# FFN one's second half: who issues the weight-sum transfers, ring depths, and the order of the tail

**Profiler page.** One profiled execution on the slowest core, in us unless ns is written; L12 is line 12 of the kernel. 1 busy time (PEld: TensorE's weight loads), 2 busy tenths in 40 slices (PEclk: granted clock), 3 DMA queues, 4 the chain that ended last, 5 costly groups with the idle time before them and its releaser, 6 DMA issues. The chain is left out here.

```text
span 1448.4 us, 17384 instructions; the slowest of 8 cores (1431.3 to 1448.4 us)
## 1 busy us (share of the span) xinstructions
PE 1284.8 (89%) x6418; PEld 1071.8 (74%) x6418; DVE 948.4 (65%) x1376; ACT 569.6 (39%) x867; POOL 195.8 (14%) x256
## 2 busy tenths in 40 slices
PE   3896999989989999988989999798889888886996
PEld 1375878878878878877767888687767767776785
DVE  1887678678678678687455569577642316636885
ACT  3472322222322322322444555344543335536673
POOL 0031212112122112112100113222021001000000
PEclk9998999999999999999999999999989998978899
DMA  9524576566666666566877666565220000326692
GB/s 265 180 87 123 183 226 195 176 191 198 192 203 200 208 211 209 178 210 178 256 229 236 191 189 183 179 194 186 80 95 1 1 15 0 117 87 246 221 341 77
DMA packets 132804, 243.98 MB, mean 168 GB/s; under 512 B 11120, under 2 KB 69872, under 8 KB 129776
## 3 DMA queue, kind: packets, MB, share of 16 engines
q1 hardware_dynamic: 132720, 242.86, 53.2%
HBM read 204.81 MB, written 38.01 MB: 168 GB/s over the span
## 5 line engine op out<-in xcount | busy, mean ns | idle before, releaser
L61 PE MATMUL bank<-b_hi,s_hi 128*128 128x512 f32 x620 | 246.3, 397 | 9.0 <-DVE s_lo L715 8.4
L62 PE MATMUL bank<-b_lo,s_hi 128*128 128x512 f32 x620 | 243.1, 392 | 0.0
L63 PE MATMUL bank<-b_hi,s_lo 128*128 128x512 f32 x620 | 242.3, 391 | 0.0
L356 DVE CUSTOM_DVE_ANT_0 ada_w<-ada_w,cond_context 128x1024 f32<-128x1024 f32 x80 | 100.1, 1251 | 86.9 <-DMA ada_w<-in_w_ada 86.3
L61 PEld LDWEIGHTS bank<-b_hi,s_hi 128*128 128x128 f32 x620 | 117.6, 190 | 36.6 <-DVE s_lo L715 9.7
L61 PE MATMUL bank<-bc_hi,s_hi 128*128 128x256 f32 x352 | 105.5, 300 | 37.6 <-DVE v L979 36.5
L63 PEld LDWEIGHTS bank<-b_hi,s_lo 128*128 128x128 f32 x620 | 117.3, 189 | 24.9
L61 PE MATMUL bank<-yu_hi,yw_hi 128*128 128x512 f32 x308 | 123.2, 400 | 13.9 <-DVE yu_lo L1228 9.8
L62 PEld LDWEIGHTS bank<-b_lo,s_hi 128*128 128x128 f32 x620 | 117.6, 190 | 23.7 <-issue 1.1
L62 PE MATMUL bank<-yu_lo,yw_hi 128*128 128x512 f32 x308 | 121.7, 395 | 0.0
L63 PE MATMUL bank<-yu_hi,yw_lo 128*128 128x512 f32 x308 | 121.5, 395 | 0.0
(11 more groups left out here) (356 smaller groups left out, 2916.2 us busy)
## 6 DMA issues: line engine op xcount, KB each, us to landing
ada_w<-in_w_ada SPq DMA_DIRECT2D x80, 512.0 KB, 4.3
w_raw<-in_f_in SPq DMA_DIRECT2D x44, 512.0 KB, 6.3
g_raw<-in_f_in SPq DMA_DIRECT2D x11, 2048.0 KB, 14.3
yu_raw<-u_op SPq DMA_DIRECT2D x77, 256.0 KB, 3.5
w2s<-in_f_out SPq DMA_DIRECT2D x88, 128.0 KB, 3.7
w_s<-w2s SPq DMA_DIRECT2D x44, 256.0 KB, 4.2
u_op<-v SPq DMA_DIRECT2D x44, 256.0 KB, 4.4
yw_raw<-w_s SPq DMA_DIRECT2D x44, 256.0 KB, 3.1
```

The lines of the kernel that those rows point to most:

```text
L61: pe.matmul(acc, w[0], x[0], start=start, stop=False)
L62: pe.matmul(acc, w[0], x[1], start=False, stop=False)
L63: return pe.matmul(acc, w[1], x[0], start=False, stop=stop)
L356: dve.tensor_tensor_reduce(out=junk, in0=w, in1=by, scale=1.0, scalar=0.0, op0=ALU.mult, op1=ALU.add, accum_out=out).then_inc(ada_mul, 1)
```

**Timings so far.**

- times of 3 runs, us: 1539.69, 1451.45, 1549.23 (median 1539.69)
- profiled execution, us: 1450.27
- its span, slowest core (core 7), us: 1448.4 (all cores 1431.3 to 1448.4)
- PE busy: 1284.8 us, 89% of the span
- VectorE busy: 948.4 us, 65%
- ScalarE busy: 569.6 us, 39%
- GpSimd busy: 195.8 us, 14%
- granted TensorE clock, mean by core: 0.940 to 0.949

**Reference program.**

```python
def ffn_sublayer(x, g_pre, g_post, shift, scale, gate, w_in, w_out):
    h = modulate(rmsnorm(x, g_pre), shift, scale)
    a, b = jnp.split(h @ w_in, 2, axis=-1)
    y = (jax.nn.silu(a) * b) @ w_out
    return x + MACARON_WEIGHT * gate[:, None, :] * rmsnorm(y, g_post)

# per layer
h_lat = ffn_sublayer(h_lat, ..., ffn1_w_in, ffn1_w_out)
h_ctx = ffn_sublayer(h_ctx, ..., ffn1_w_in, ffn1_w_out)
a_lat = modulate(rmsnorm(h_lat, norm_pre[1]), m_lat[3], m_lat[4])
a_ctx = modulate(rmsnorm(h_ctx, norm_pre[1]), m_ctx[3], m_ctx[4])
y_lat, _ = token_mixing(a_lat, a_ctx, angles, p, False)
h_lat = h_lat + m_lat[5] * rmsnorm(y_lat, norm_post[1])
h_lat = ffn_sublayer(h_lat, ..., ffn2_w_in, ffn2_w_out)
```

**Change tried.** GpSimd issues the loads and stores of the 44 `w2s` pieces itself and starts them when its own program starts; SyncE's list no longer has them. The latent ring has 9 slots in place of 5 and the context ring 6 in place of 4. A latent slot's split is placed 4 steps ahead of its product and a context slot's 3 steps ahead, in place of 2, and the first loads of the ring are issued earlier in the first half's last round. The sums of squares of norm steps 0 to 2 are made by VectorE and those of steps 3 to 5 by TensorE; GpSimd makes none. The residual loads come in eight pieces each. The list behind the context steps is laid out anew: when the `ow`, `tm` and `ks` tiles are loaded and split, and how the projections are placed between the norms.

```diff
--- before.py
+++ after.py
@@ -154,8 +154,8 @@
...
         a_lo = [put(f"a_lo{c}", [P, DK, w], F32R, at=kb((56, 88, 112)[c])) for c, (_, w, _) in enumerate(CHUNKS)]
-        Y_RING, YC_RING = 5, 4
-        Y_AT, YC_AT = (104, 112, 120, 128, 136), (124, 134, 104, 114)
+        Y_RING, YC_RING = 9, 6
+        Y_AT, YC_AT = (72, 80, 88, 104, 96, 112, 120, 128, 136), (112, 72, 122, 132, 82, 92)
@@ -415,9 +415,9 @@
...
         def norm_bank(q, n):
-            return (0, 4, 0, 1, 0, 1)[n]
...
-        SUMMED = 4
+            return n % 2
...
+        SUMMED = 3
@@ -429,18 +429,18 @@
...
-        def norm_accumulate(pool, q, n, k):
+        def norm_accumulate(dve, q, n, k):
             w = CHUNKS[q.steps[n][1]][1]
-            pool.wait_ge(q.squared, n * DK + k + 1)
+            dve.wait_ge(q.squared, n * DK + k + 1)
             if k >= 2:
-                pool.wait_ge(q.summed, n * (DK - 1) + k - 1)
+                dve.wait_ge(q.summed, n * (DK - 1) + k - 1)
             acc = norm_sq(q, n, 0)[:, 0:w]
-            pool.tensor_tensor(acc, acc, norm_sq(q, n, k)[:, 0:w], ALU.add).then_inc(q.summed, 1)
+            dve.tensor_tensor(acc, acc, norm_sq(q, n, k)[:, 0:w], ALU.add).then_inc(q.summed, 1)
...
             if n < 4:
-                pe.wait_ge(u_s, U_ADDS + (13, 18, 25, 26)[n])
+                pe.wait_ge(u_s, U_ADDS + (13, 26, 25, 26)[n])
@@ -526,7 +526,7 @@
...
             again, loads = x_again[c]
-            eng.wait_ge(again, 16 * (loads + 1))
+            eng.wait_ge(again, 16 * (loads + DK))
@@ -851,32 +851,30 @@
...
-        def w2s_load(sp, i):
-            if i >= len(PIECES):
-                return
+        def w2s_load(pool, i):
...
             if i:
-                sp.wait_ge(w2s_out, 16 * i)
+                pool.wait_ge(w2s_out, 16 * i)
             for a in range(2):
-                sp.dma_start(w2s[:, a], f1_out[2 * p + a].rearrange("p (h m) -> p h m", h=2)[:, :, x * P:(x + 1) * P])\
+                pool.dma_start(w2s[:, a], f1_out[2 * p + a].rearrange("p (h m) -> p h m", h=2)[:, :, x * P:(x + 1) * P])\
...
-        def w2s_store(sp, i):
-            if i >= len(PIECES):
-                return
+        def w2s_store(pool, i):
             p, x = PIECES[i]
-            sp.wait_ge(w2s_done, i + 1)
-            sp.dma_start(w2_s[:, p, :, x * P:(x + 1) * P].rearrange("k p m -> p k m"),
-                         w2s[:, :, :, :].rearrange("p a h m -> p (a h) m")).then_inc(w2s_out, 16)
+            pool.wait_ge(w2s_done, i + 1)
+            pool.dma_start(w2_s[:, p, :, x * P:(x + 1) * P].rearrange("k p m -> p k m"),
+                           w2s[:, :, :, :].rearrange("p a h m -> p (a h) m")).then_inc(w2s_out, 16)
...
             for i in range(len(PIECES)):
+                w2s_load(pool, i)
...
                 pool.tensor_tensor(a12, a12, a11, ALU.subtract).then_inc(w2s_done, 1)
+                w2s_store(pool, i)
@@ -951,7 +949,7 @@
...
                     silu(n, 3, 7)
-            for s in range(2):
+            for s in range(Y_LEAD):
@@ -1081,60 +1079,59 @@
...
                     y_low(dve, 0)
+                    y_low(dve, 1)
...
                     u_turn(dve, n, 3)
-            y_low(dve, 1)
+            y_low(dve, 2)
             times_ctx(H - 1)
+            y_low(dve, 3)
...
             w1_load(sp, 2)
-            for i in range(2):
-                w2s_load(sp, i)
-                w2s_store(sp, i)
...
                 gate = n % 2 == 1
-                piece = 2 * n
...
-                w2s_load(sp, piece)
+                if n == H - 1:
+                    y_load(sp, 0)
...
                 unit_load(1)
-                w2s_store(sp, piece)
...
                     u_store(sp, n, 0)
+                if n == H - 1:
+                    y_load(sp, 1)
+                    y_load(sp, 2)
                 unit_load(2)
-                w2s_load(sp, piece + 1)
                 if n == H - 1:
-                    y_load(sp, 0)
+                    y_load(sp, 3)
...
                 if n == H - 1:
-                    y_load(sp, 1)
+                    y_load(sp, 4)
...
                     u_store(sp, n, 2)
-                w2s_store(sp, piece + 1)
-            y_load(sp, 2)
+            y_load(sp, 5)
             u_store(sp, H - 1, 3)
-            y_load(sp, 3)
+            y_load(sp, 6)
+            y_load(sp, 7)
             u_store(sp, H - 1, 4)
-            sp.wait_ge(ada_mul, ADA_A + len(UNITS))
-            sp.dma_start(rope[:, :], rope_wa).then_inc(rope_in, 16)
-            y_load(sp, 4)
...
+            y_load(sp, 8)
...
+        Y_LEAD, YC_LEAD = 4, 3
@@ -1163,33 +1160,45 @@
...
+        def yc_load(sp, s):
+            t = s - YL
+            if t >= 4:
+                y_read(sp, s - 4)
+            for dst, src in ((ycu_hi, uc_h), (ycu_lo, uc_l)):
+                sp.dma_start(dst[t % YC_RING][:, :].bitcast(F32), src[t]).then_inc(u_in[s % 4], 16)
...
                 rows_out(sp, 0, H // 2 - 1)
-            if s < 2:
-                sp.wait_ge(p_mm, steps_before(H - 1) + STEP_OF[4 + s] + 1)
-            elif s == 2:
+                sp.wait_ge(s_lo_s, entry(H - 1, 0))
+            elif s == 1:
+                sp.wait_ge(s_lo_s, entry(H, 0))
+            elif s == 3:
+                sp.wait_ge(p_mm, steps_before(H - 1) + STEP_OF[4] + 1)
+            elif s == 5:
+                sp.wait_ge(p_mm, steps_before(H - 1) + STEP_OF[5] + 1)
+            elif s == 6:
                 sp.wait_ge(p_mm, steps_before(H))
-            elif s == 3:
+            elif s == 7:
...
                 rows_out(sp, 1, H // 2)
-            elif s == 4:
+            elif s == 8:
...
                     rows_out(sp, b, H // 2)
-            elif s < YL:
-                y_read(sp, s - 5)
-            elif s < YL + YC_RING:
-                y_read(sp, (YL - 4, YL - 3, YL - 1, YL - 1)[s - YL])
-            else:
+            elif s >= YL + YC_RING:
                 y_read(sp, s - YC_RING)
+            elif s >= YL:
+                y_read(sp, (69, 73, 73, 73, 74, 76)[s - YL])
+            elif s >= Y_RING:
+                y_read(sp, s - Y_RING)
...
                 sp.dma_start(yc_raw[t % YC_RING][:, :], f1_out[t]).then_inc(w2_in[s % 4], 16)
-                for dst, src in ((ycu_hi, uc_h), (ycu_lo, uc_l)):
-                    sp.dma_start(dst[t % YC_RING][:, :].bitcast(F32), src[t]).then_inc(u_in[s % 4], 16)
+                if t < 4:
+                    yc_load(sp, s)
@@ -1273,8 +1282,6 @@
...
                     pe.wait_ge(u_s, U_ADDS + 16 + m + 2)
-                    if m == 0:
-                        pe.wait_ge(n2.rooted, 2)
@@ -1355,75 +1367,82 @@
...
                 at(61 + 3 * k // 2, ("sc", (0, k)))
-                at(62 + 3 * (k + 1) // 2 - (k == DK - 1), ("sq", (1, k)))
+                at((62, 64, 65, 67, 68, 70, 71, 72)[k], ("sq", (1, k)))
+                at(C + 1 + k // 3, ("sq", (2, k)))
+                at(C + 14 + k, ("sc", (2, k)))
+                if k < 6:
+                    at(C + 16 + k, ("sq", (3, k)))
+                if k < 5:
+                    at(C + 17 + k, ("ps", (3, k)))
             for k in range(DK + 2):
-                at(76 + k, ("sc", (1, k)))
-            for k in range(DK):
-                at(C + 1 + k // 2, ("sq", (2, k)))
-                at(C + 9 + k, ("sc", (2, k)))
-                at(C + 11 + k if k < DK - 1 else C + 17, ("sq", (3, k)))
-            for n, x in enumerate((60, 75, C + 7, C + 20)):
-                at(x, ("sum", n), ("root", n))
-            at(C + 11, *many("h", 0, 1))
-            at(C + 13, *many("hc", 0, 1))
-            at(C + 21, ("sc", (3, 0)))
+                at(C + 4 + k, ("sc", (1, k)))
+            for n, x, y in ((0, 58, 60), (1, 74, C + 2), (2, C + 4, C + 6)):
+                at(x, ("acc", n))
+                at(y, ("sum", n), ("root", n))
+            at(C + 7, *many("h", 0, 1))
+            at(C + 14, *many("hc", 0, 1))
+            at(C + 16, *many("owl", 0, 1))
+            at(C + 20, *many("ow", 0, 1))
...
             for s in range(NY):
-                if s + 2 < NY:
-                    order.append(("w", s + 2))
+                for x in range(NY):
+                    if x >= Y_LEAD and s == x - (Y_LEAD if x < YL else YC_LEAD):
+                        order.append(("w", x))
...
                 order += after[s]
+                for x in range(Y_RING, NY):
+                    if s == (x - Y_RING if x < YL else (71, 73, 73, 73, 74, 76)[x - YL] if x < YL + YC_RING else
+                             x - YC_RING):
+                        order.append(("ld", x))
+                if YL + 4 <= s + 4 < NY:
+                    order.append(("ldu", s + 4))
...
-            order += [("ev", b) for b in range(4, 8)]
-            order += many("tml", *range(4))
-            for k in range(DK):
-                order += [("sc", (3, 1 + k)), ("sq", (4, k))]
+            order += [("x", (2, k)) for k in range(DK)] + many("owl", 2, 3) + many("tml", *range(TM_IN))
```

(117 more changed lines are left out.)

**Outcome.** New time over old: 0.9602, so faster.

The changed kernel takes 1392.88 us (median of 4 runs, 1390.08 to 1393.68). Against the kernel before on the same chips the ratio is 0.9602, 95% interval 0.9573 to 0.9631: about 58 us, 4.0%.

A forecast was written before the change was run, and what follows sets the result against it. TensorE was taken as the bound, busy 1284.8 of 1448.4 us; 19 + 6 + 9 - 4 - 5 = 25 us of gain gave 1424 us, 8 times in 10 between 1396 and 1454.

The forecast's parts named there:

- a quarter of PE's 36.5 us: First half, PE's wait for VectorE's product v: without the pieces in SyncE's queue a quarter comes back, 9 us.
- forecast gain of 25 us: Whole kernel: the sum 19 + 6 + 9 - 4 - 5 = 25 us.
- 19 us of idle time: 680 to 1070 us: longer rings and earlier loads take away half of about 39 us of idle PE, 19 us.
- 6 us of low clock: 680 to 1070 us: with the idle time, some 6 us of low clock go too.
- the high DMA rates at the entry to the second half: Entry to the second half: idle PE and low clock were read as short rings, transfers reaching 289 and 313 GB/s there.
- 4 us in the opening: Opening: pieces starting at once beside its loads, where PE already waits 19.1 us for the first squares, cost 4 us.
- The 5 us for VectorE's new sums and new waits of the tail: Near the norms and in the tail: VectorE's 21 sums of about 0.7 us and waits from the new order cost 5 us.
- The feared case: Pieces at 19 us end near 840 us, step 22 due near 790; 50 us lost, 1475 us; slower over 2%: 0.11.

**Why the prediction had the direction right and the size wrong.**

**The main cause.** Most of the 58 us that the change won is in FFN one's first half, which shortened by 37.1 us. That came from one thing: the 44 weight-sum pieces (sums of blocks of w_out that GpSimd makes) no longer stand in SyncE's queue. With the issue of the pieces moved to GpSimd and started at once, and nothing else, the kernel took 0.9763 of its old time, about 34 us less; with GpSimd as issuer but SyncE still waiting for the pieces at the same places, it took 1.0033 of it, no gain. The path is: SyncE sits in a wait for a piece's store or sums (69.9 and 34.1 us of its queue's time between 100 and 680 us) and then issues the piece's transfers, the next load of adaLN weights (ada_w) behind them starts late, VectorE waits for it in the middle of its list (86.3 us, afterwards 33.5 us), its product v comes late, and PE stands still before the context product (36.5 us, afterwards 11.2 us). One such place in the kernel before, SyncE's queue (start us, duration us): it stands still from 418.7 to 422.3 us for the last piece's store, and ada_w follows at 424.65 us, while VectorE had finished with the one buffer of ada_w by 422.83 us. For that load VectorE then stands idle for 2.59 us, until 430.83 us.

```profile
418.23 0.46 SPq L869 DMA_DIRECT2D w_s<-w2s  x1
422.31 1.19 SPq L861 DMA_DIRECT2D w2s<-in_f_out  x2
423.54 0.59 SPq L826 DMA_DIRECT2D u_op<-v  x1
424.18 0.43 SPq L826 DMA_DIRECT2D u_op<-u_f  x1
424.65 0.45 SPq L328 DMA_DIRECT2D ada_w<-in_w_ada  x1
```

**The first half: mechanism right, size wrong.** The prediction named this path (ada_w late because its load stands in SyncE's queue behind waits for GpSimd, so VectorE and its product v are late), but expected only a quarter of PE's 36.5 us back, 9 us. The first half shortened by 37.1 us: the wait for v gave back 25.3 us, and the context products themselves 11.5 us. They were slow because they came right behind the waits: where PE had stood still for 5.43 us, until 420.54 us, the granted clock was 0.50 from 420.5 to 425.5 us, its level of 1.2 GHz, and a product of 128x256 took 0.41 us; from 425.6 us on the clock was 1.00, 2.4 GHz, where such a product takes 0.28 us. Before and after, PE's groups in the first half (busy us, mean ns | idle before):

```profile
L61 PE MATMUL bank<-bc_hi,s_hi 128*128 128x256 f32 x319 | 96.2, 302 | 37.6 <-DVE v L979 36.5 <-ACT v L902 1.1
L62 PE MATMUL bank<-bc_lo,s_hi 128*128 128x256 f32 x320 | 95.5, 298 | 0.0
L63 PE MATMUL bank<-bc_hi,s_lo 128*128 128x256 f32 x320 | 95.3, 298 | 0.0
```

```profile
L61 PE MATMUL bank<-bc_hi,s_hi 128*128 128x256 f32 x320 | 92.4, 289 | 11.3 <-DVE v L977 11.2
L63 PE MATMUL bank<-bc_hi,s_lo 128*128 128x256 f32 x320 | 91.6, 286 | 0.0
L62 PE MATMUL bank<-bc_lo,s_hi 128*128 128x256 f32 x320 | 91.5, 286 | 0.0
```

The three groups are 287.0 us busy before and 275.5 us after, while the granted clock of the stretch rose from 0.97 to 0.99. 25.3 and 11.5 make 36.8 of the 37.1 us. This mis-sized term, 9 us for 37, is 28 of the 33 us by which the forecast gain of 25 us fell short of 58. It is the step that failed. The quarter was a guess: no row stood behind it, and the term held nothing for the slower products behind a wait. SyncE's own waits stood in the trace of the kernel before and would have given the term a source. Its queue, 100 to 680 us (us in total, times, longest us):

```profile
SPq L328 <- DVE mods L356: 235.3, 57, 6.6
SPq L861 <- DMA w_s<-w2s: 69.9, 23, 5.1
SPq L869 <- POOL w2s L879: 34.1, 12, 7.5
```

The last two, 104.0 us, are waits for pieces, each with an ada_w load somewhere behind it. The Trainium skill, page "Perfetto Trace Analysis", section "DMA Optimizations", says that balancing transfers over the issuing engines may help if descriptor generation is the bottleneck, which shows as an issuing engine busy with slices. Here moving them helped although SyncE was not busy throughout: between 100 and 680 us its queue waited 401 us. Waits alone were enough to keep the loss when the transfers had gone. But SyncE then waited 232.8 us for pieces, not 104.0, so how the old loss divides between its waits and the 68 us or so of issuing the pieces is not shown.

**The second half: size near, reason partly wrong, and partly luck.** The prediction expected 19 us of idle time and 6 us of low clock back from the longer rings. Latent and context steps together gave 31.8 us: PE's idle time among them fell from 23.0 to 2.0 us, and its products there took 10.9 us less, as the clock rose from 0.97 (latent) and 0.92 (context) to 1.00. That the 19 us came so close to 21 is luck: they were half of 39 us of idle time, of which 10 us lie behind the context steps, where the rings no longer act, and rings were not what gave most of the context steps' share. For the latent steps the reason was right: with rings and leads put back to 5, 4 and 2 they took 223.3 us in place of 213.2. For the context steps it was wrong: with the short rings they took 72.4 us, hardly more than 69.0, against 87.0 before. The larger part of their gain came from a line that the prediction did not weigh. ScalarE's list had the high part of a normed tile in the same entry as VectorE's scaling of it; each waited for the other, and a trip round both took 5.5 us for a step of 2.8 us of products. Making the high part one list entry later in the old kernel cut the context steps from 87.0 to 75.3 us and the kernel to 0.9918 of its time; making it early again in the new one brought 77.9 us in place of 69.0. Nor did the high DMA rates at the entry to the second half (289 and 313 GB/s) mark a short ring, as the prediction read them: the changed kernel moves 284 to 367 GB/s between 680 and 710 us, and PE is busy there without a break.

**The charges.** The early start of the pieces was charged with 4 us in the opening; the opening took 6.6 us longer, and 8.3 us in the run with this part alone, while it took 54.1 us when GpSimd issued them later. The wait that the prediction named, for the first squares, did not grow (19.1 us before, 18.3 us afterwards); PE's waits for shift_w did, from 7.9 to 10.0 us, and the clock from 30 to 50 us was 0.66 to 0.68, where it had been 0.83 and 1.00. The 5 us for VectorE's new sums and new waits of the tail were about right in sum. The sums showed no cost: with them on GpSimd again, the latent steps took 4.9 us more. The new list behind the context steps lost 5.9 us, with a new wait of 7.9 us of PE for kvx. What in the list makes kvx late was not tried.

**The feared case.** A piece was feared to take 19 us when issued by GpSimd, which waits, sums and stores one piece after another. In the changed kernel the first load is issued at 1.4 us and the last store at 581.0 us:

```profile
L859 POOL DMA_DIRECT2D w2s<-in_f_out x88: 705/717/876, 1.4 to 575.0; - x88
L865 POOL DMA_DIRECT2D w_s<-w2s x44: 775/775/784, 13.4 to 581.0; - x44
```

That is 13.2 us a piece. The last store is issued 114 us ahead of the first load of the sums, at 695.0 us, for the latent step that starts at 712.9 us. The case did not come near. The prediction had the place of that step wrong, too: it put it near 790 us in the kernel before, where its products start at 755.6 us and the load of its sums at 744.9 us, so by its own working pieces of 19 us would have cost some 85 us, not 50.

**What stays open.** The pieces alone gave 34 us and the later a_hi alone 12 us; putting the rings back took away 10.1 + 3.4 us by stage. That makes 60 us, less 5.9 us lost in the list, against 58 us in all. The parts overlap: the later a_hi is worth 11.7 us of context steps in the old kernel and 8.9 us in the new one, and all the rest of the change, without it, 9.1 us. What in that rest opened the context steps beyond the rings' 3.4 us, the new places in the list or the residual loads in pieces, was not separated. The share of the norm sums, about 5 us by stage, is not resolved by the total.

**What to carry to other kernels.**

A queue that issues transfers in order is a serial program: list its waits as well as its transfers, and ask of each wait which later load it holds back and who needs that load. Price a wait of PE with the slow products right behind it: here the 25 us of waiting that went took 11 us of slower products with it. Where two engines follow one list, look for an entry in which A waits for B's operation of the same entry while B's next entry waits for A; here one entry of distance cut ScalarE's wait from 27.0 to 8.8 us.

**What the runs showed of the hardware.**

A load of 128 KB issued by GpSimd occupied its engine for 717 ns and landed in 3.5 us (median) in the changed kernel, and in 3.9 us where only the issue of the pieces was moved; issued by SyncE in the kernel before, the same load took 552 ns to issue and landed in 3.7 us. The Trainium skill, page "DMA: Bandwidth & Descriptors", section "Latency and other measured facts", puts the first byte at about 1 us from GpSimd against 0.6 us from SyncE; in these landing times no such gap shows. With the issue of the pieces alone moved, their 23.08 MB went through GpSimd's software queue in 7744 packets, while SyncE's queue lost 47,168 packets and the same 23.07 MB. The time that the packets took was 5.3% of the 16 engines' span for the pieces, and SyncE's queue fell from 53.2% of 1448.4 us to 47.1% of 1409.4 us. Before, and with the pieces moved (packets, MB, share):

```profile
q1 hardware_dynamic: 132720, 242.86, 53.2%
```

```profile
q1 hardware_dynamic: 85552, 219.79, 47.1%
q0 software_dynamic: 7744, 23.08, 5.3%
```
